# Two norms ahead of split products: the last squares and the mean accumulated on TensorE, the first tile in two pieces, fewer ScalarE steps, filler products in the waits

## The chip, the cores and the metric

One Trainium2 chip, all 8 cores. Every core runs the same program, on the same prompt, and keeps its own 128 prompt rows and its own one of 8 samples from the attention on. The metric is the device time of one execution in microseconds, that of the slowest core.

## What is computed

Two decoder layers for a prompt of 1024 tokens and 8 samples of 4 tokens, model width 1024. Layer 0 mixes with RWKV-7 and an S5 state space model, layer 1 with differential attention. Around the mixers, for each layer:

```python
h = rmsnorm(x, norm_mix) * (1 + sc_m) + sh_m
x = x + g_m * (mixer(h) @ w_out)
h = rmsnorm(x, norm_mlp) * (1 + sc_f) + sh_f
x = x + g_f * (square(relu(h @ w_up)) @ w_down)
# rmsnorm(x, g) = x * rsqrt(mean(x * x) + 1e-6) * g
```

All values are fp32. Shift `sh`, scale `sc` and gate `g` come from the condition, one set for the prompt, one for the sample of the core.

## The kernel before

Each engine has its own instruction stream, written out by hand. A step that others wait for is signalled with a name, as in `("h_ready", layer, w, k)`, and a waiting engine names it. Every instruction of VectorE and ScalarE is waited for by its own engine before the next begins (`do`).

Layout: activations are turned, features on partitions. `m.xT[:, k, :]` is tile k of 8, 128 features by T = 1028 columns, of which the first TP = 1024 are the prompt and the last 4 the sample. A matrix product fills a set of three PSUM banks with the columns `CHUNKS` = 0..342, 342..684, 684..1028. Two sets (banks 0 to 2 and 3 to 5) alternate; `set_done` says that TensorE has filled one, `set_free` that it has been read. Banks 6 and 7 lie outside the sets.

Split products: from the output projection of layer 0 to the value projection of layer 1, fp32 products are made of three rounded ones, high x high, low x high and high x low. ScalarE casts a weight item (1 MB, 256 output features of all 1024 inputs, or 256 inputs of a down projection) to `w_hi`, VectorE subtracts to get `w_lo` (`split_weights`). Two such pairs exist. When a pair is made, its ring slot is free (`weights_used`), and SyncE, whose queue holds all weight loads in the order of the items, issues the load of the item two places on. An item is 144 products: two tiles x 8 k steps x 3 kinds x 3 chunks for a projection with 8 k steps, eight tiles x 2 x 3 x 3 for a down projection.

Norm (0,1) stands between the output projection and the first MLP. Norm (1,0) stands between that MLP and the key projection. Each goes like this:

- VectorE adds a tile's product to `x` (`residual_tile` in two instructions, prompt columns 0..684 and 684..1024, then `residual` for the 4 sample columns). The tile is then `x_tile`.
- ScalarE squares the tile into one of two buffers `m.sq` (`square`), VectorE adds the square to `m.ssq` (`add_squares`), one tile behind the residual.
- After the eighth addition TensorE multiplies `m.ssq` with `m.mean1`, a matrix of 1/1024, in plain fp32 (`norm_sums`): the mean square, on every partition.
- ScalarE takes the logarithm of the three chunks, then exp(-0.5 ...) over all columns, which is `m.rstd` (`std`). Log and exponential each have their table loaded.
- For each k VectorE multiplies `x` by `rstd` into `m.sq`, ScalarE scales and shifts in place, once for the prompt and once for the 4 sample columns, and casts to `h_hi`, and VectorE subtracts to `h_lo` (`split_norm`, `h_ready`).
- TensorE starts the first item (`first_split_item`), which takes both tiles of it together and waits for `h_ready` k by k.

In norm (0,1) the weights of the four next items are split in between, behind tiles 1, 3, 5 and 7. In the MLP up and down projections of 16 groups alternate, with `x` updated after each group.

Of the kernel before, what the change touches and what calls it, by code (L numbers as in the profile page):

```python
# [40 lines left out]
TAIL = TP - 2 * CH  # L41
TILES = [(i * P, P) for i in range(TP // P)] + [(TP, NS)]
# [123 lines left out]
def weight_stream(w):  # L166
# [37 lines left out]
    "norm": "squares ssq sq_added std h_ready h_scaled h_hi y_hi y_split",  # L204
    "split": "w_hi w_split split_used hid_sq hid_hi",
    "tile": "x_tile set_done set_free relu hidden mixed weights_used z_scaled z_ready z_used z_copied",
# [213 lines left out]
class Memory:  # L420


    def __init__(self, nc, ctx):
# [62 lines left out]
        norm = work[:, BIG:BIG + 4 * T]  # L486
        self.sq = norm[:, 0:2 * T].rearrange("p (i t) -> p i t", i=2)
# [396 lines left out]
def tensor_program(nc, block, led, m):  # L884
# [4 lines left out]
    def _(pe):  # L889
# [38 lines left out]
        def first_split_item(n, src_hi, src_lo, ready):  # L928

            pe.wait_ge(*when("w_split", n))  # L930
            hi, lo = (w.rearrange("p (k c) -> p k c", k=KT) for w in (m.whi[m.pair(n)], m.wlo[m.pair(n)]))
            i = n_tile[0]
            n_tile[0] += 2
            for t in range(2):
                pe.wait_ge(*when("set_free", i + t - 2))
            for k in range(KT):
                pe.wait_ge(*when(*ready[k]))
                for t in range(2):
                    ts = slice(t * P, t * P + P)
                    for w, h, first, end in ((hi, src_hi, True, False), (hi, src_lo, False, False), (lo, src_hi, False, True)):  # L940
                        for c, (t0, t1) in enumerate(CHUNKS):
                            last = mm(banks[:, 3 * ((i + t) % 2) + c, 0:t1 - t0], w[:, k, ts], h[:, k, t0:t1],
                                      first and k == 0, end and k == KT - 1)
                    if k == KT - 1:
                        last.then_inc(*sig("pe", ("set_done", i + t), *([("split_used", n)] if t else [])))
# [252 lines left out]
        norm_sums((0, 1))  # L1198
# [18 lines left out]
        norm_sums((1, 0))  # L1217
# [583 lines left out]
def vector_program(nc, block, led, m):  # L1801
# [5 lines left out]
    def _(ve):  # L1807
# [67 lines left out]
        def add_squares(tag, k):  # L1875

            ve.wait_ge(*when("squares", tag, k))
            tt(m.ssq, m.ssq, m.sq[:, k % 2, :], ALU.add, ("sq_added", tag, k), *([("ssq", tag)] if k == KT - 1 else []))
# [23 lines left out]
        def split_norm(layer, w):  # L1902

            next_set()
            ve.wait_ge(*when("std", (layer, w)))
            for k in range(KT + 1):
                if k < KT:
                    if k >= 2:
                        ve.wait_ge(*when("h_hi", layer, w, k - 2))
                    tt(m.sq[:, k % 2, :], m.xT[:, k, :], m.rstd, ALU.mult, ("h_scaled", layer, w, k))  # L1910
                if k:
                    ve.wait_ge(*when("h_hi", layer, w, k - 1))
                    tt(m.hlo[:, k - 1, :], m.sq[:, (k - 1) % 2, :], m.hhi[:, k - 1, :], ALU.subtract,
                       ("h_ready", layer, w, k - 1))
# [101 lines left out]
        def residual_tile(k, gate):  # L2016
# [5 lines left out]
            stt(two, banks[:, s:s + 2, 0:CH], gate[:, 0:1], two, ALU.mult, ALU.add)  # L2022
            stt(x[:, 2 * CH:TP], banks[:, s + 2, 0:TAIL], gate[:, 0:1], x[:, 2 * CH:TP], ALU.mult, ALU.add)
            return n, x[:, TP:T], banks[:, s + 2, TAIL:TAIL + NS], gate[:, 1:2]
# [7 lines left out]
        for k in range(KT):  # L2032
            tile = residual_tile(k, m.modT[:, 0, G_M + k, :])
            residual(*tile, ("x_tile", (0, 1), k))
            if k >= 2:
                add_squares((0, 1), k - 1)
            if k == KT - 1:
                add_squares((0, 1), k)
            if k % 2:
                split_weights(AT_OUT[0] + k // 2 + 2)  # L2040
        split_norm(0, 1)

# [10 lines left out]
        def down(g):  # L2053

            final = g == N_GROUP - 1
            for k in range(KT):
                tile = residual_tile(k, m.modT[:, 0, G_F + k, :])
                residual(*tile, *([("x_tile", (1, 0), k)] if final else []))
                if final and k >= 2:
                    add_squares((1, 0), k - 1)  # L2060
# [17 lines left out]
        add_squares((1, 0), KT - 1)  # L2078
# [621 lines left out]
def scalar_program(nc, block, led, m, a):  # L2700
# [4 lines left out]
    def _(ac):  # L2705
# [78 lines left out]
        def roots(dst, step, **kw):  # L2784

            logs(dst, **kw)
            act(dst, dst, ACT.Exp, step, scale=-0.5)

# [7 lines left out]
        def squares(layer, w, between=None):  # L2796

            for k in range(KT):
# [3 lines left out]
            roots(m.rstd, ("std", (layer, w)), bias=m.eps[:, 0:1])  # L2802
# [267 lines left out]
        def split_norm(layer, w):  # L3070

            for k in range(KT):
                ac.wait_ge(*when("h_scaled", layer, w, k))
                u, G, sh = m.sq[:, k % 2, :], m.gain[:, layer, w, k, :], m.modT[:, layer, (SH_M, SH_F)[w] + k, :]
                for i, cols in enumerate((slice(0, TP), slice(TP, T))):
                    act(u[:, cols], u[:, cols], ACT.Identity, bias=sh[:, i:i + 1], scale=G[:, i:i + 1])
                cp(m.hhi[:, k, :], u, ("h_hi", layer, w, k))
# [6 lines left out]
        split_norm(0, 1)  # L3084

# [269 lines left out]
```

## Time and profile before

| | us |
|---|---|
| median of 3 timed runs | 2518.08 |
| lowest and highest of them | 2448.54, 2600.16 |
| the profiled execution, its own time | 2436.84 |
| its span, from the first to the last instruction of the slowest core (core 5) | 2435.1 |
| spans of all 8 cores | 2403.2 to 2435.1 |
| TensorE busy with products | 2178.1 (89%) |
| VectorE busy | 1171.0 (48%) |
| ScalarE busy | 718.0 (29%) |

The profile is one execution, seen on its slowest core. A duration of an instruction is from its start to its end; for a row of several it is the time that they cover together. An unrounded fp32 product leaves two records of TensorE, a rounded one leaves one. Matmul is TensorE's product, DVE is VectorE, ACT is ScalarE, SPq is the queue on which SyncE issues loads. Lines L891, L1815, L1821, L1824, L2714 and L2717 are helpers (`mm`, `tt`, `stt`, `cp`, `act` and ScalarE's `cp`), so an operation is told by its tiles. `work` holds `m.sq`, `m.ssq`, `m.rstd` and `h_lo`.

### The profile page before, as it was taken

The numbers are of one execution on the slowest core, as the hardware profiler recorded it, in microseconds if no ns is written. First come the engines' busy times: TensorE is split into PE (matmuls) and PEld (weight loads), VectorE is DVE, ScalarE is ACT, GpSimd is POOL, SyncE is SP. The second block draws the span as 40 slices with busy tenths as digits, with TensorE's granted clock in tenths as the row PEclk, the third lists the DMA queues.
The fourth block names the chain that finished last, engine by engine and source line by source line (L and its number), as shares of the span: only waits on it lengthen the run. The fifth ranks groups of instructions, "written<-read, shape, count | busy, mean of one in ns | idle before, by whom it ended". The sixth has DMA issues, their size and how long they took to land.

```text
span 2435.1 us, 45645 instructions; the slowest of 8 cores (2403.2 to 2435.1 us)
## 1 busy us (share of the span) xinstructions
PE 2178.1 (89%) x19645; PEld 1881.5 (77%) x19645; DVE 1171.0 (48%) x2214; ACT 718.0 (29%) x1295; POOL 71.8 (3%) x130
## 2 busy tenths in 40 slices
PE   6899898888888987797999999999999799967897
PEld 4555665656566876597999999999999798845797
DVE  3235554555554877434544544544556710163412
ACT  4423442444343223314312112111112521142200
POOL 1000000000000300000000000000000000022000
PEclk8898998988888989898999999999999899987898
DMA  9210210302322220031111111111111011234695
GB/s 282 77 35 19 82 34 19 114 19 78 117 90 88 73 88 19 18 122 35 35 52 35 52 53 35 51 54 35 38 67 35 18 35 36 70 122 165 193 280 168
DMA packets 150284, 185.10 MB, mean 76 GB/s; under 512 B 4410, under 2 KB 138961, under 8 KB 149828
## 3 DMA queue, kind: packets, MB, share of 16 engines
q1 hardware_dynamic: 142712, 162.06, 21.1%
q0 software_dynamic: 6480, 19.48, 2.4%
q8 instruction: 156, 2.56, 0.4%
q10 hardware_dynamic: 892, 0.65, 0.1%
q14 instruction: 44, 0.36, 0.1%
HBM read 176.02 MB, written 6.14 MB: 75 GB/s over the span
## 4 chain that ended last, share of the span: by engine, by line
PE 71%; DVE 13%; issue 8%; ACT 6%; DMA 1%; ACTq 1%; another core or an unknown queue 0%; DVEq 0%; POOL 0%; SPq 0%; POOLq 0%
PE banks L891 69%; PE banks L895 3%; DVE x_buffer L1821 3%; DVE work L1815 3%; DVE mix_buffer L1815 2%; DVE w_lo L1815 2%; DVE work L1821 1%; ACT work L2714 1%; DMA weight_ring<-in_diff_w_qkv 1%; ACT L2714 1%; ACT h_buffer L2714 1%; ACT x_buffer L2714 1%; ACT work L2717 1%; ACTq L2727 1%; DVE work L1824 0%
## 5 line engine op out<-in xcount | busy, mean ns | idle before, releaser
L1821 DVE SCALAR_TENSOR_TENSOR x_buffer<-banks,modT,x_buffer 128x684 f32<-128x684 f32 (+2 forms) x408 | 234.5, 575 | 137.1 <-PE banks L891 125.5
L891 PE MATMUL banks<-h_hi,w_hi 128*128 128x342 f32 (+1 forms) x1152 | 247.2, 323 | 22.4 <-DVE h_lo L1815 19.6
L891 PE MATMUL banks<-h_buffer,weight_ring 128*128 128x342 f32 (+1 forms) x672 | 235.2, 485 | 16.4 <-ACT h_buffer L2714 10.2
L891 PE MATMUL banks<-h_lo,w_hi 128*128 128x342 f32 (+1 forms) x1152 | 246.4, 322 | 0.0
L891 PE MATMUL banks<-h_hi,w_lo 128*128 128x342 f32 (+1 forms) x1152 | 246.0, 322 | 0.0
L891 PE MATMUL banks<-work 64*64 64x64 f32 (+5 forms) x3584 | 203.5, 267 | 34.4 <-DVE work L1821 7.1
L1815 DVE TENSOR_TENSOR work<-work 128x64 f32<-128x64 f32 (+6 forms) x184 | 103.5, 562 | 257.3 <-ACT work L2714 252.2
L891 PEld LDWEIGHTS banks<-h_hi,w_hi 128*128 128x128 f32 x1152 | 195.6, 190 | 25.6 <-issue 25.6
L891 PEld LDWEIGHTS banks<-work 64*64 64x64 f32 (+4 forms) x3584 | 146.9, 141 | 87.7 <-issue 33.4
L891 PEld LDWEIGHTS banks<-h_lo,w_hi 128*128 128x128 f32 x1152 | 195.9, 191 | 0.0
L891 PEld LDWEIGHTS banks<-h_hi,w_lo 128*128 128x128 f32 x1152 | 195.8, 190 | 0.0
L891 PEld LDWEIGHTS banks<-h_buffer,weight_ring 128*128 128x128 f32 x672 | 125.0, 198 | 81.4 <-issue 31.9
L891 PE MATMUL banks<-hidden_hi,w_hi 128*128 128x342 f32 (+1 forms) x768 | 164.5, 322 | 6.9 <-DVE x_buffer L1821 6.9
L2717 ACT CAST w_hi<-weight_ring 128x2048 fp32r<-128x2048 f32 x44 | 83.9, 1908 | 278.0 <-PE banks L891 267.4
L891 PE MATMUL banks<-hidden_lo,w_hi 128*128 128x342 f32 (+1 forms) x768 | 163.6, 321 | 0.0
L2714 ACT ACTIVATE work<-banks 128x684 f32<-128x684 f32 (+5 forms) x118 | 59.6, 505 | 350.3 <-PE banks L891 347.3
L891 PE MATMUL banks<-hidden_hi,w_lo 128*128 128x342 f32 (+1 forms) x768 | 162.8, 320 | 0.0
L1815 DVE TENSOR_TENSOR w_lo<-weight_ring,w_hi 128x2048 fp32r<-128x2048 f32 x44 | 100.9, 2292 | 117.4 <-ACT w_hi L2717 116.8
L2717 ACT COPY work<-banks 128x128 f32<-128x128 f32 (+8 forms) x224 | 76.0, 339 | 227.3 <-PE banks L891 161.5
L891 PEld LDWEIGHTS banks<-hidden_hi,w_hi 128*128 128x128 f32 x768 | 128.2, 189 | 11.5 <-DVE x_buffer L1821 11.3
L891 PEld LDWEIGHTS banks<-hidden_hi,w_lo 128*128 128x128 f32 x768 | 130.3, 189 | 0.0
L891 PEld LDWEIGHTS banks<-hidden_lo,w_hi 128*128 128x128 f32 x768 | 129.5, 188 | 0.0
(297 smaller groups left out, 3270.2 us busy)
## 6 DMA issues: line engine op xcount, KB each, us to landing
weight_ring<-in_w_ada SPq DMA_DIRECT2D x48, 1024.0 KB, 6.3
weight_ring<-in_w_up SPq DMA_DIRECT2D x32, 1024.0 KB, 5.5
weight_ring<-in_w_down SPq DMA_DIRECT2D x32, 1024.0 KB, 5.8
weight_ring<-in_diff_w_qkv SPq DMA_DIRECT2D x12, 1024.0 KB, 4.9
weight_ring<-in_w_out SPq DMA_DIRECT2D x8, 1024.0 KB, 7.5
weight_ring<-in_w_in_ab SPq DMA_DIRECT2D x12, 512.0 KB, 6.3
x_spill<-x_buffer SPq DMA_DIRECT2D x1, 4112.0 KB, 23.4
x_buffer<-x_spill SPq DMA_DIRECT2D x1, 4112.0 KB, 13.6
```

Of the source, the lines that this page charges most:

```text
L891: return nc.tensor.matmul(out, lhsT, rhs, start=start, stop=stop)
L895: return nc.tensor.transpose(out, in_, m.ident[0:k, 0:k])
L1815: do(v.tensor_tensor(out, x, y, op), *steps)
L1821: do(v.scalar_tensor_tensor(out=out, in0=x, scalar=s, in1=y, op0=o1, op1=o2), *steps)
L2714: do(nc.scalar.activation(out, x, f, bias=bias, scale=scale, **kw), *steps)
L2717: do(nc.scalar.copy(out, x), *steps)
L2727: ac.dma_start(dst, src).then_inc(*sig("actdma", step, by=16))
```

## The change

It touches norms (0,1) and (1,0) and the first split item behind each.

- VectorE adds only squares 1 to 6 to `ssq`. The eighth square stays in `m.sq` and is multiplied with `mean1` itself, into the same banks as `ssq`. The addition of square 6 is put ahead of the residual of the last tile.
- The last square, the logarithm and the root are made in two pieces, columns 0..684 and 684..1028 (`PARTS`). The first square piece starts after the first instruction of the last residual (`x_part`). The logarithm's table is loaded ahead of the last square.
- `split_norm`: VectorE multiplies by gain and root in one instruction, ScalarE adds the shift and rounds to `h_hi` in one instruction, VectorE adds the shift again and subtracts `h_hi`. The sample columns of all eight tiles are done at once in a buffer of their own (`m.hs`). k = 0 goes in two pieces, and the first item takes chunks 0 and 1 of k = 0 before chunk 2.
- TensorE issues products that nothing reads, into bank 7 (`keep_busy`): five rounded ones of 512 columns ahead of the sums, three unrounded ones behind them, two more when the first piece of the root is ready.
- In norm (0,1) the fourth split of weights goes behind `split_norm`.

```diff
+PARTS = [(0, 2 * CH), (2 * CH, T)]
@@ first_split_item (TensorE)
+            norm = ready[0][0] == "h_ready"
             for k in range(KT):
-                pe.wait_ge(*when(*ready[k]))
-                for t in range(2):
+                for chunks in (((0, 1), (2,)) if norm and k == 0 else ((0, 1, 2),)):
+                    pe.wait_ge(*(when(*ready[k], chunks[0] // 2) if norm and k == 0 else when(*ready[k])))
+                    for t in range(2):
...
+        def keep_busy(n, lhs, rhs):
+
+            for _ in range(n):
+                mm(banks[:, 7, 0:512], lhs, rhs)
+
+        def split_norm_sums(tag):
+
+            n = n_tile[0]
+            n_tile[0] += 1
+            keep_busy(5, m.hhi[:, 0, 0:P], m.hhi[:, 0, 0:512])
+            pe.wait_ge(*when("set_free", n - 2))
+            pe.wait_ge(*when("ssq", tag))
+            for c, (t0, t1) in enumerate(CHUNKS):
+                mm(banks[:, 3 * (n % 2) + c, 0:t1 - t0], m.mean1[:, :], m.ssq[:, t0:t1], True, False)
+            for c, (t0, t1) in enumerate(CHUNKS):
+                if c != 1:
+                    pe.wait_ge(*when("squares", tag, KT - 1, c // 2))
+                last = mm(banks[:, 3 * (n % 2) + c, 0:t1 - t0], m.mean1[:, :], m.sq[:, 1, t0:t1], False, True)
+                if c:
+                    last.then_inc(*sig("pe", ("set_part", n, c // 2), *([("set_done", n)] if c == 2 else [])))
+            keep_busy(3, m.mean1[:, :], m.xT[:, 0, 0:512])
+            pe.wait_ge(*when("std", tag, 0))
+            keep_busy(2, m.mean1[:, :], m.xT[:, 0, 0:512])
@@ split_norm (VectorE)
+            def scaled(k, cols, *step):
+
+                cols = slice(*cols)
+                stt(m.sq[:, k % 2, cols], m.xT[:, k, cols], gain[:, k, 0:1], m.rstd[:, cols], ALU.mult, ALU.mult,
+                    ("h_scaled", layer, w, k, *step))
+
+            def low(k, cols, *step):
+
+                cols = slice(*cols)
+                ve.wait_ge(*when("h_hi", layer, w, k, *step))
+                stt(m.hlo[:, k, cols], m.sq[:, k % 2, cols], shift[:, k, 0:1], m.hhi[:, k, cols], ALU.add, ALU.subtract,
+                    ("h_ready", layer, w, k, *step))
+
+            ve.wait_ge(*when("std", (layer, w), 0))
+            scaled(0, prompt[0], 0)
+            ve.wait_ge(*when("std", (layer, w), 1))
+            scaled(0, prompt[1], 1)
+            tt(m.hs[:, :, :], m.xT[:, :, TP:T], mid(m.rstd[:, TP:T], KT), ALU.mult)
+            tt(m.hs[:, :, :], m.hs[:, :, :], rep(gain[:, :, 1], NS), ALU.mult)
+            tt(m.hs[:, :, :], m.hs[:, :, :], rep(shift[:, :, 1], NS), ALU.add, ("h_few", layer, w, 0))
+            low(0, prompt[0], 0)
+            scaled(1, (0, TP))
+            ve.wait_ge(*when("h_few", layer, w, 1))
+            tt(m.hlo[:, :, TP:T], m.hs[:, :, :], m.hhi[:, :, TP:T], ALU.subtract)
+            low(0, prompt[1], 1)
+            for k in range(1, KT):
+                if k + 1 < KT:
+                    scaled(k + 1, (0, TP))
+                low(k, (0, TP))
@@ norm (0,1) (VectorE)
         for k in range(KT):
-            tile = residual_tile(k, m.modT[:, 0, G_M + k, :])
+            if k == KT - 1:
+                add_squares((0, 1), k - 1)
+            tile = residual_tile(k, m.modT[:, 0, G_M + k, :], *([("x_part", (0, 1))] if k == KT - 1 else []))
             residual(*tile, ("x_tile", (0, 1), k))
...
-            if k % 2:
+            if k % 2 and k < KT - 1:
                 split_weights(AT_OUT[0] + k // 2 + 2)
         split_norm(0, 1)
+        split_weights(AT_OUT[0] + KT // 2 + 1)
@@ squares (ScalarE)
+            act(m.eps[:, 3:4], m.eps[:, 0:1], ACT.Ln)
+            ac.wait_ge(*when("sq_added", tag, KT - 3))
+            for i, (t0, t1) in enumerate(PARTS):
+                ac.wait_ge(*when("x_tile" if i else "x_part", tag, *([KT - 1] if i else [])))
+                act(m.sq[:, 1, t0:t1], m.xT[:, KT - 1, t0:t1], ACT.Square, ("squares", tag, KT - 1, i))
+            n, s = next_set()
+            ac.wait_ge(*when("set_part", n, 0))
+            act(m.rstd[:, 0:2 * CH].rearrange("p (c t) -> p c t", c=2), banks[:, s:s + 2, 0:CH], ACT.Ln, bias=m.eps[:, 0:1])
+            ac.wait_ge(*when("set_part", n, 1))
+            act(m.rstd[:, 2 * CH:T], banks[:, s + 2, 0:T - 2 * CH], ACT.Ln, ("set_free", n), bias=m.eps[:, 0:1])
+            for i, (t0, t1) in enumerate(PARTS):
+                act(m.rstd[:, t0:t1], m.rstd[:, t0:t1], ACT.Exp, ("std", tag, i), scale=-0.5)
@@ split_norm (ScalarE)
+            def high(k, cols, *step):
+
+                ac.wait_ge(*when("h_scaled", layer, w, k, *step))
+                act(m.hhi[:, k, cols], m.sq[:, k % 2, cols], ACT.Identity, ("h_hi", layer, w, k, *step),
+                    bias=m.modT[:, layer, (SH_M, SH_F)[w] + k, 0:1])
+
+            high(0, slice(0, 2 * CH), 0)
+            high(0, slice(2 * CH, TP), 1)
+            ac.wait_ge(*when("h_few", layer, w, 0))
+            cp(m.hhi[:, :, TP:T], m.hs[:, :, :], ("h_few", layer, w, 1))
+            for k in range(1, KT):
+                high(k, slice(0, TP))
```

## Rows read from the trace of the kernel before

**Rows 1.** The page: the span.

```profile
span 2435.1 us, 45645 instructions; the slowest of 8 cores (2403.2 to 2435.1 us)
```

**Rows 2.** Stretches of TensorE: from:to, length, busy (records), granted clock, DMA share, GB/s.

```profile
1030.70:1032.70 2.00, 0.00 (x0) 1.00 0.00 0
1033.10:1036.50 3.40, 3.40 (x14) 0.50 0.38 131
...
1144.50:1149.00 4.50, 4.42 (x15) 0.50 0.00 0
...
1887.50:1889.80 2.30, 0.05 (x1) 1.00 0.00 0
1889.80:1893.10 3.30, 0.00 (x0) 0.50 0.00 0
...
2032.00:2034.10 2.10, 0.01 (x1) 1.00 0.00 0
2034.20:2036.00 1.80, 1.80 (x16) 1.00 0.00 0
```

**Rows 3.** Timeline through norm (0,1): start, length, engine, operation, [idle before].

```profile
1126.59 1.79 DVE L1821 SCALAR_TENSOR_TENSOR x_buffer<-banks,modT,x_buffer 128x684 f32<-128x684 f32 x3 [8.34 <-PE banks L891]
1128.42 2.49 DVE L1815 TENSOR_TENSOR work<-work 128x1028 f32<-128x1028 f32 x2
...
1130.97 3.80 PE L891 MATMUL banks<-work,mean 128*128 128x342 f32 x6 [4.48 <-DVE work L1815]
...
1133.88 0.37 SPq L704 DMA_DIRECT2D weight_ring<-in_w_up  x1
1134.86 1.71 ACT L2714 ACTIVATE work<-banks,eps 128x342 f32<-128x342 f32 x3 [1.89 <-PE banks L891]
1136.58 1.28 ACT L2714 ACT_TABLE_LOAD   x1
1137.88 1.06 ACT L2714 ACTIVATE work<-work 128x1028 f32<-128x1028 f32 x1
...
1140.37 1.66 ACT L2714 ACTIVATE work<-work,modT,gain 128x1024 f32<-128x1024 f32 x2 [1.43 <-DVE work L1815]
...
1143.21 1.23 DVE L1815 TENSOR_TENSOR h_lo<-work,h_hi 128x1028 fp32r<-128x1028 f32 x1 [1.68 <-ACT h_hi L2717]
```

**Rows 4.** The chain that ended last, in order of time: start, length, what.

```profile
1057.94 68.55 PE banks L891 x432
...
1144.58 25.04 PE banks L891 x144
...
1906.68 24.64 PE banks L891 x144
```

**Rows 5.** Timeline of VectorE at the end of the MLP, ahead of norm (1,0).

```profile
1887.54 1.23 DVE L1815 TENSOR_TENSOR work<-work 128x1028 f32<-128x1028 f32 x1
...
1888.80 1.80 DVE L1821 SCALAR_TENSOR_TENSOR x_buffer<-banks,modT,x_buffer 128x684 f32<-128x684 f32 x3
```

**Rows 6.** Groups by form, busy us and mean ns; last, TensorE's timeline before the output projection.

```profile
L1821 DVE SCALAR_TENSOR_TENSOR x_buffer<-banks,modT,x_buffer 128x684 f32<-128x684 f32 x136 | 126.5, 930 | 127.5 <-PE banks L891 125.5
...
L1821 DVE SCALAR_TENSOR_TENSOR h_buffer<-h_buffer,work 128x1024 f32<-128x1024 f32 x8 | 10.3, 1284 | 0.3
...
L1815 DVE TENSOR_TENSOR work<-work 128x32 f32<-128x32 f32 x37 | 7.3, 197 | 3.7 <-ACT work L2714 2.5
L2714 ACT ACTIVATE x_buffer<-x_buffer 128x512 f32<-128x512 f32 x40 | 25.2, 630 | 0.9
...
L2714 ACT ACTIVATE work<-work,vecT 128x512 f32<-128x512 f32 x8 | 5.8, 722 | 0.3
...
1024.75 5.93 PE L891 MATMUL banks<-x_buffer,weight_ring 128*128 128x344 f32 x20
```

**Rows 7.** Timeline of ScalarE in the norm after the attention: a square, then a logarithm.

```profile
2288.78 0.42 ACT L2714 ACTIVATE mix_buffer<-x_own 128x264 f32<-128x264 f32 x1 [3.18 <-DVE x_own L1815]
2290.07 0.37 ACT L2714 ACTIVATE mix_buffer<-banks,eps 128x132 f32<-128x132 f32 x1 [0.87 <-PE banks L891]
```

More of the change, by code:

```diff
@@ L203 @@
              "mod_sums mod_copied mod_turned mod_biased ident_made",
-    "norm": "squares ssq sq_added std h_ready h_scaled h_hi y_hi y_split",
+    "norm": "squares ssq sq_added std h_ready h_scaled h_hi y_hi y_split x_part h_few",
     "split": "w_hi w_split split_used hid_sq hid_hi",
-    "tile": "x_tile set_done set_free relu hidden mixed weights_used z_scaled z_ready z_used z_copied",
+    "tile": "x_tile set_done set_part set_free relu hidden mixed weights_used z_scaled z_ready z_used z_copied",
     "mix_in": "lora_ready sg_ready lw_ready lwa_done lwa_made s0_in sout_out rwkv_done vecs_made",
@@ L935, in first_split_item @@
                 pe.wait_ge(*when("set_free", i + t - 2))
+            norm = ready[0][0] == "h_ready"
             for k in range(KT):
-                pe.wait_ge(*when(*ready[k]))
-                for t in range(2):
[L939 to L945, printed above, removed]
+                for chunks in (((0, 1), (2,)) if norm and k == 0 else ((0, 1, 2),)):
+                    pe.wait_ge(*(when(*ready[k], chunks[0] // 2) if norm and k == 0 else when(*ready[k])))
+                    for t in range(2):
+                        ts = slice(t * P, t * P + P)
+                        for w, h, first, end in ((hi, src_hi, True, False), (hi, src_lo, False, False),
+                                                 (lo, src_hi, False, True)):
+                            for c in chunks:
+                                t0, t1 = CHUNKS[c]
+                                last = mm(banks[:, 3 * ((i + t) % 2) + c, 0:t1 - t0], w[:, k, ts], h[:, k, t0:t1],
+                                          first and k == 0, end and k == KT - 1)
+                        if k == KT - 1:
+                            last.then_inc(*sig("pe", ("set_done", i + t), *([("split_used", n)] if t else [])))
         def split_item(n, tiles, kts, src_hi, src_lo, ready=None):
@@ L1877, in add_squares @@
             ve.wait_ge(*when("squares", tag, k))
-            tt(m.ssq, m.ssq, m.sq[:, k % 2, :], ALU.add, ("sq_added", tag, k), *([("ssq", tag)] if k == KT - 1 else []))
+            last = KT - 1 if tag == (0, 0) else KT - 2
+            tt(m.ssq, m.ssq, m.sq[:, k % 2, :], ALU.add, ("sq_added", tag, k), *([("ssq", tag)] if k == last else []))
         for k in range(1, KT):
@@ L1904, in split_norm @@
             next_set()
[L1905 to L1914, printed above, removed]
+            gain, shift = m.gain[:, layer, w, :, :], m.modT[:, layer, (SH_M, SH_F)[w]:(SH_M, SH_F)[w] + KT, :]
+            prompt = ((0, 2 * CH), (2 * CH, TP))
+            def scaled(k, cols, *step):
[23 more added lines that the diff above has]
+                low(k, (0, TP))
         def split_weights(n):
@@ L2796, in squares @@
         def squares(layer, w, between=None):
-            for k in range(KT):
+            tag = (layer, w)
+            for k in range(KT - 1):
                 square(layer, w, k)
```

32 lines of the change are left out of this document (12 added, 20 removed).

## The prediction

> **What bounds the kernel now.** I read the span first [rows 1], then the table of stretches with the granted clock [rows 2], then the engines' timeline through the two norms [rows 3, 5], the chain that ended last [rows 4], and prices by form [rows 6]. The chain lies on TensorE nearly everywhere in the split-product stages: 432 products of 342 to 344 columns in one unbroken piece of 68.55 us, 0.159 us each [rows 4]. It leaves TensorE for long at two places only, and these are the two norms that the change rewrites. Norm (0,1) stands before the first MLP: the last output product ends at 1057.94 + 68.55 = 1126.49 and the next split product starts at 1144.58, 18.1 us later. Norm (1,0) stands before the key and value products: products end at 1887.55 [rows 2] and begin again at 1906.68 [rows 4], 19.1 us later. All else in those waits is one line of dependent work: residual of the last tile, two additions of squares, three products with `mean1`, three logs, a table load, the exponential, a multiplication, two scaling steps, a cast, a subtraction [rows 3]. No second engine is late: so a microsecond off this line comes off the span, until the next product waits for something else.
>
> The waits have a second price. TensorE falls from its 2.4 GHz level to the 1.2 GHz level 2.3 us after it goes idle [rows 2], so the three `mean1` products take 3.80 us instead of 1.78 (three at 0.593: 20 records, which are ten products of the same unrounded kind, take 5.93 us [rows 6]), and the next item starts at the low level for 4.5 us [rows 2]. The item of 144 products takes 25.04 and 24.64 us [rows 4] where 144 x 0.159 is 22.9.
>
> **The change, norm (0,1).** Times count from the end of the products, T = 1126.49.
>
> Before: residual 0.1 to 1.9, additions to 4.4, sums 4.5 to 8.3, logs 8.4 to 10.1, table load and exponential to 12.5, multiplication to 13.8, scaling and cast to 16.6, subtraction to 18.0, product at 18.1 [rows 3].
>
> After, step by step. (a) The last square starts when the first 684 columns of the residual are in, at T + 0.1 + 0.93 [rows 6]. ScalarE costs 0.630 for 512 columns and 1.064 for 1028 [rows 3, 6], 0.84 ns a column, so 684 cost 0.775 and 344 cost 0.49: the pieces end near T+1.9 and T+2.5. (b) Beside this TensorE runs five fillers of 512 columns. I take 0.159 x 512/342 = 0.24 each, since both operands are rounded as those of the split products are; at the price of unrounded products it would be 0.593 x 512/344 = 0.88 each. So the fillers end at T+1.2, at worst at T+4.4. (c) The additions are off the path: six squares are summed on VectorE while the last tile is multiplied, and the seventh is added by TensorE. The three products with `ssq` end at T+3.0, those with the last square at T+4.2 (two chunks) and T+4.8. (d) The log of 684 columns costs the 0.57 of a 342-column log plus 342 x 0.83 ns, 0.85, the second 0.57: T+5.1 and T+5.7. The load of the log's table is issued before the last square, where ScalarE has nothing to do, and in a later norm squares and log follow each other with no load between them [rows 7], so they share a table. Then 1.28 for the other table and 0.775 for the exponential: first piece at T+7.8, second at T+8.3. (e) VectorE multiplies by gain and root in one instruction, 0.93 for 684 columns: T+8.8. (f) ScalarE adds the shift and rounds in one instruction: 0.722 for 512 columns with an operand pointer [rows 6], 0.87 for 684, T+9.7; this stands for two steps of 1.66 in sum and a cast behind them [rows 3]. (g) VectorE meanwhile has queued the second piece (0.57) and three steps on 32 columns (0.20 each [rows 6]), which delay the subtraction to T+10.1; with its 0.93 the first product starts near T+11.1, 7.0 earlier.
>
> The first k step is not fed to the end. Behind the subtraction VectorE has the next full multiplication (1.28 [rows 6]), the few columns and the second piece; then multiplication 2 and subtraction 1, so k = 1 is ready some 4.7 us after the first product, when 18 products x 0.159 = 2.9 are over: a hole of 1.7 to 1.9. From there a k step costs VectorE 2 x 1.28 + 0.06 = 2.6 and ScalarE 0.722 + 512 x 0.83 ns = 1.15, under the 2.9 of TensorE. The item ends 4.8 + 7 x 2.86 = 24.8 after its start, T+35.9, against 1169.62 - T = 43.1 before: **7.2 us less**.
>
> **Norm (1,0).** Here VectorE is already late when the products end: it does the addition of square 5 at 1887.54 and the residual of the last tile at 1888.80 [rows 5]. The addition of square 6 is moved ahead of that residual, which starts 1.26 later, at 1890.06; its first piece ends at 1891.0, the square at 1891.8. The `ssq` products wait from 1888.7 for the addition (1890.04), and end at 1891.9; the sums of the first two chunks end at 1893.1. The rest as above: log 1894.0 and 1894.6, load 1895.9, first root 1896.7, first product 1900.0, item end 1924.8 against 1906.68 + 24.64 = 1931.3: **6.5 us less**.
>
> **What is moved or added beside it.** One split of weights goes behind norm (0,1). Its slot's refill, issued at 1133.88 [rows 3], then leaves some 24 us later, and everything behind it on SyncE's queue with it; it is wanted three items of 22.9 us on, so it costs nothing; without that cover it would cost its landing time. The split is a cast and a subtraction of 2048 columns, 1.9 and 2.3 by the prices per column (0.83 ns on ScalarE, 1.04 on VectorE, each with about 0.2). VectorE is done with the norm near T+29, the split near T+32, and the item before it ends at T+35.9: cover of 4 us. The three fillers behind the sums (fp32, 0.88 each) end at T+7.4, before the root; the two behind the first root end at T+9.6, before the first product. They cost nothing at the high level. At the low level they do (rival A). Everything after an item follows it; in the MLP and value stages loads are issued when a slot is freed, so they move with it.
>
> The Trainium skill (VectorE: DVE Perf Modes, "The TRN2 errata") speaks against the pieces: each instruction on SBUF pays a fixed latency, so small tiles should be avoided. This trace shows such a term: 0.197 for 32 columns on VectorE. By that rule the pieces would cost two to three fixed terms on each engine; by the rows they are paid behind the first piece, and only the three small steps (0.3) reach the path.
>
> **Sum.** 7.2 + 6.5 = 13.7. The profiled execution took 2436.84 (span 2435.1), so 2423.1, a ratio of 0.9944. Three timed runs of the same kernel lie at 2448.54, 2518.08 and 2600.16: the profiled one is 3.2% under their median. Put on the median: 2518.08 x 0.9944 = **2504**.
> Bounds: fillers at 0.88 take back 3.2 and 1.8, leaving 8.7; a clock lost in the hole of the first k step takes about 1.9 each (3.4 us at half speed), leaving 9.9. Upward, no hole at all gives 3.6 more, 17.3. I stay at 13.7, since the split operands are those of the 0.159 row. For the hole rows point both ways: after an idle 2.05 us the clock fell for 3.4 us, after one of 2.1 us in the value stage it stayed [rows 2]; the hole is shorter than both.
>
> **Rivals.** A: the clock falls in spite of the fillers. Then the six sums take 3.80 + 3.80 instead of 3.56, the root comes 3.3 us later, and the fp32 fillers, now 1.75 each, stand ahead of the first product: sums end at T+8.8, three fillers at T+14.1, two at T+17.6, 0.5 before the old start (0.2 in norm (1,0)), and the item starts at the low level as now. Nothing that counts is left, 2436 for this execution. For it: the fall after 2.05 us with short idle pieces. Against: the longest idle ahead of the sums is 1.4 us in norm (1,0), none in (0,1). Chance 0.2. The Trainium skill (TensorE: Matmul & The Clock Gate, "A second HAM failure mode") says that short idles between groups of products make the clock swing; that is this rival.
> B: one gain is lost behind the norm, because the moved split or the loads of the key weights are late. It decides once a k step costs VectorE or ScalarE more than TensorE's 2.86 us, instead of 2.6, by enough to use up the cover of 4 us. Half is kept: 2430. Nothing in the rows speaks for it. Chance 0.1.
> C, slower: the half-rate clock holds on through the first item, because its feeding has holes. The item then takes 144 x 0.286 = 41.2 instead of 25, minus the 0.3 of rival A: 16 each, 2469. It decides at 4.5 + 2 x 0.3 = 5.1 us of low level in the item; the row shows 4.5 with products in stock all the time [rows 2]. Chance 0.04.
> D: the change does not do what it says, since square and log do not share a table, and two loads come back on the path: 2.6 each, 2428. Chance 0.04.
>
> **How the numbers follow.** Forecast 0.62, A 0.2, B 0.1, C and D 0.04 each. All lie between 2419 and 2469 for this execution, ratios 0.993 to 1.013. What the range must hold is not they but the spread of the runs: 2448.54 to 2600.16 for one program. Low end: a median that sits as low as the profiled execution with the full gain, 2436.84 - 17.3 and a little under, 2416. High end: 2560, which leaves out a median as high as the highest run with its ratio (2585). Two per cent, 49 us, is about what a measurement of this kernel tells from no change, and no case reaches it: within 0.96, faster 0.02, slower 0.02, both for the spread.
>
> **What would show it.** In the profile after: first split product 11 us after the last one in norm (0,1) and 12.4 in (1,0); three `mean1` products in 1.8 us; granted clock 1.00 across both waits; VectorE 2.6 us per k step; item 24.8 us; a hole of 1.7 in its second k step. Wrong: a granted clock of 0.50 in the waits, a table load between square and log, or a wait for the weights at the end of the item.

## The result, and the profile after

Over 39 runs of each kernel the median went from 2434.78 to 2420.10 us; the ratio is 0.9935, 95% interval 0.9922 to 0.9948, and the profiled execution took 2415.18 us. Some runs of either kernel are several per cent longer, with a lower clock on the cores of one die; the ratio leaves them out, a median of all runs does not, and the table's row for cores 4 to 7 alone leaves out four cores of such a die. The three runs of the kernel before that were known ahead of the prediction (2448.54, 2518.08 and 2600.16 us) are among its 39, of which the lowest took 2426.14 us.

The change makes the kernel 0.65% faster. The forecast of the change, a ratio of 0.9944, lies inside the interval. The number that it was turned into, 2504 us, is above the median of both kernels. The two profiled executions differ by 21.7 us, more than the forecast 13.7; where the rest comes from is said below, with the distances.

The profile after is seen on core 2, whose T (end of the last product ahead of norm (0,1)) is 1119.71. The timeline through norm (0,1), start, length, engine, operation, [idle before], without TensorE's weight loads, to be held against [rows 3]:

```profile
1119.55 1.32 PE L893 MATMUL banks<-h_hi 128*128 128x512 f32 x5
1119.82 1.80 DVE L1851 SCALAR_TENSOR_TENSOR x_buffer<-banks,modT,x_buffer 128x684 f32<-128x684 f32 x3 [7.07 <-PE banks L893]
1120.71 3.62 PE L893 MATMUL banks<-work,mean 128*128 128x342 f32 x12
1120.86 1.33 ACT L2769 ACTIVATE work<-x_buffer 128x684 f32<-128x684 f32 x2 [7.98 <-DVE x_buffer L1851]
1123.85 1.41 ACT L2769 ACTIVATE work<-banks,eps 128x684 f32<-128x684 f32 x2 [1.65 <-PE banks L893]
1124.17 2.74 PE L893 MATMUL banks<-x_buffer,mean 128*128 128x512 f32 x6
1125.28 1.28 ACT L2769 ACT_TABLE_LOAD   x1
1126.58 1.29 ACT L2769 ACTIVATE work<-work 128x684 f32<-128x684 f32 x2
1127.40 1.99 PE L893 MATMUL banks<-x_buffer,mean 128*128 128x512 f32 x4 [0.49 <-ACT work L2769]
1127.45 1.54 DVE L1851 SCALAR_TENSOR_TENSOR work<-x_buffer,gain,work 128x684 f32<-128x684 f32 x2 [5.84 <-ACT work L2769]
1128.48 1.48 ACT L2769 ACTIVATE h_hi<-work,modT 128x684 fp32r<-128x684 f32 x2 [0.60 <-DVE work L1851]
...
1129.70 0.93 DVE L1851 SCALAR_TENSOR_TENSOR h_lo<-work,modT,h_hi 128x684 fp32r<-128x684 f32 x1
...
1130.78 0.55 PE L893 MATMUL banks<-h_hi,w_hi 128*128 128x342 f32 x2 [1.39 <-DVE h_lo L1851]
...
1135.49 0.74 PE L893 MATMUL banks<-h_hi,w_hi 128*128 128x342 f32 x3 [1.44 <-DVE h_lo L1851]
```

What to see: the first split product starts (1130.78) at T+11.07 instead of T+18.09. Six sums with the mean (12 records) take 3.62 us, where three took 3.80. No table load stands between the square at 1120.86 and the logarithm. The last row is the second k step: TensorE waits 1.44 us for its operand.

TensorE's stretches after, columns as in [rows 2]: its clock is at the 2.4 GHz level (1.00) in both waits and in the items behind them. Before, it fell to the 1.2 GHz level (0.50) inside the waits and stayed there for the start of the item.

```profile
1119.80:1130.70 10.90, 9.09 (x27) 1.00 0.00 0
1130.80:1135.40 4.60, 3.25 (x18) 1.00 0.01 2
1135.50:1155.60 20.10, 20.10 (x126) 1.00 0.06 17
1873.50:1876.10 2.60, 1.13 (x5) 1.00 0.00 0
1876.10:1886.20 10.10, 8.32 (x22) 1.00 0.00 0
1891.00:1911.00 20.00, 19.99 (x126) 1.00 0.07 21
```

The timeline into norm (1,0), T = 1873.48, to be held against [rows 5]. The addition of square 6 now follows that of square 5 directly (x2 in the first row), and the last residual starts behind it; the sums wait for it, 1.47 us behind the first fillers. The first split product is at T+12.83.

```profile
1873.46 2.49 DVE L1845 TENSOR_TENSOR work<-work 128x1028 f32<-128x1028 f32 x2
...
1875.99 1.79 DVE L1851 SCALAR_TENSOR_TENSOR x_buffer<-banks,modT,x_buffer 128x684 f32<-128x684 f32 x3
1876.10 3.76 PE L893 MATMUL banks<-work,mean 128*128 128x342 f32 x12 [1.47 <-DVE work L1845]
...
1879.38 1.41 ACT L2769 ACTIVATE work<-banks,eps 128x684 f32<-128x684 f32 x2 [1.01 <-PE banks L893]
...
1886.31 0.55 PE L893 MATMUL banks<-h_hi,w_hi 128*128 128x342 f32 x2 [1.40 <-DVE h_lo L1851]
```

The chain that ended last shows the rest of each first item, the seven k steps behind the hole, in one piece, against 25.04 and 24.64 us for the whole item [rows 4]:

```profile
1135.49 20.20 PE banks L893 x126
...
1891.01 20.20 PE banks L893 x126
```

**Two distances.** A difference of 1 us is 0.04% of a run and no timing of whole runs shows it. A distance between two products of TensorE does: in the changed kernel D1 below lies within 0.02 us on all eight cores and D2 within 0.07. So each kernel below is judged by two distances, read on all 8 cores of one profiled execution: D1, from T to the first product of the first down projection (two items behind norm (0,1)), and D2, from the end of the products ahead of norm (1,0) to the first product of the value projection (four items behind it). Also the start of the first split product. Median of the cores; where they differ, their range. "First fillers" are the five ahead of the sums, "late fillers" the three and two behind them; "the hole" is the wait of TensorE ahead of the second k step.

| kernel | start (0,1) | D1 | start (1,0) | D2 |
|---|---|---|---|---|
| before | 18.1 | 66.08 (66.05 to 66.51) | 19.13 to 19.25 | 112.2 (112.13 to 112.54) |
| changed | 11.07 | 58.90 | 12.82 | 106.12 |
| no fillers | 10.42 | 58.25 (one core 58.71) | 12.83 (one 14.46) | 106.51 (one 108.34) |
| no first fillers | 10.42 | 58.25 | 12.83 (one 14.46) | 106.13 (one 107.70) |
| no late fillers | 11.07 | 59.54 (one 59.06) | 12.82 | 106.12 |
| more late fillers | 11.68 | 58.90 | 13.44 | 106.12 |
| few fillers | 10.42 | 58.25 (cores 4 to 7), 58.85 to 59.02 (0 to 3) | 12.82 | 106.5 (cores 4 to 7), 106.13 (0 to 3) |
| fillers alone | 16.30 | 62.23 | 17.44 | 108.84 |
| sum on VectorE | 11.45 to 12.87 | 59.23 to 60.71 | 15.0 to 15.25 | 108.5 |
| the same, filled | 11.47 | 59.30 | 13.86 | 107.17 |
| old norm steps | 13.80 | 62.1 (61.04 to 62.18) | 15.55 | 108.4 |
| whole tiles (cores 4 to 7) | 14.09 | 60.00 | 16.48 | 107.88 |
| early subtraction | 10.42 | 58.48 | 12.82 | 106.36 |
| few columns on GpSimd | 10.16 | 57.99 | 12.56 | 105.86 |

The change is worth 66.08 - 58.90 = 7.2 us at norm (0,1) and 112.2 - 106.12 = 6.1 at norm (1,0), 13.3 together. On the median before that is a ratio of 0.9945, inside the interval. Between the two stretches, from the end of D1 to the last product ahead of norm (1,0), all cores of both kernels take 694.9 to 695.0 us, so the moved split and its later load cost nothing there. What varies lies outside: T is anywhere from 1102 to 1126 us and the time behind D2 from 424 to 438 us, in one execution of one kernel. Of the 21.7 us between the two profiled executions 6.8 are such a difference in T (1126.48 on core 5, 1119.71 on core 2).

### The profile page after: what moved, and what is told of

It reads as the page before. It is cut to its first block, busy times and chain, and to the rows that moved or that the text cites. A ratio compares the mean times of both kernels' runs of the same rounds, so it can differ in the third digit from the quotient of the medians.

```text
span 2413.4 us, 45713 instructions; the slowest of 8 cores (2392.8 to 2413.4 us)
## 1 busy us (share of the span) xinstructions
PE 2184.4 (91%) x19687; PEld 1885.8 (78%) x19687; DVE 1172.8 (49%) x2224; ACT 695.2 (29%) x1269; POOL 72.1 (3%) x130
## 4 chain that ended last, share of the span: by engine, by line
PE 72%; DVE 13%; issue 7%; ACT 6%; DMA 1%; ACTq 1%; DVEq 0%; POOL 0%; POOLq 0%
PE banks L893 70%; PE banks L897 3%; DVE x_buffer L1851 3%; DVE work L1845 2%; DVE mix_buffer L1845 2%; DVE w_lo L1845 2%; DVE work L1851 2%; ACT work L2769 1%; ACT L2769 1%; ACT h_buffer L2769 1%; ACT x_buffer L2769 1%; DMA weight_ring<-in_diff_w_qkv 1%; ACT work L2772 1%; DVE h_buffer L1845 1%; DVE work L1854 0%
## 5 line engine op out<-in xcount | busy, mean ns | idle before, releaser
L893 PE MATMUL banks<-mix_buffer,work 64*64 64x64 f32 (+1 forms) x1632 | 111.8, 253 | 22.1 <-ACT h_buffer L2769 11.8
```

The costliest lines, as they stand in the source:

```text
L893: return nc.tensor.matmul(out, lhsT, rhs, start=start, stop=stop)
```

## The experiments

Only a part of each edit is shown. Runs 2, 3, 6, 7, 10 and 12 were executed once, run 4 and run 9 twice: they have no ratio, and only their distances are read.

**1. No fillers.** Is it the fillers that earn the gain?

```diff
-            keep_busy(5, m.hhi[:, 0, 0:P], m.hhi[:, 0, 0:512])
...
-            keep_busy(3, m.mean1[:, :], m.xT[:, 0, 0:512])
-            pe.wait_ge(*when("std", tag, 0))
-            keep_busy(2, m.mean1[:, :], m.xT[:, 0, 0:512])
```

> The changed kernel without its ten filler products in either norm. T is the end of the last split product ahead of the norm; in the changed kernel the next split product starts at T+11.1 and T+12.8 and the first item ends at T+36.0 and T+37.7. Theory F (the fillers earn their place by holding the clock): the granted clock falls 2.3 us after TensorE goes idle, so in norm (1,0) the sums, which wait for VectorE until T+2.5, run at the low level, the root is 2 to 3 us later, and both items start at the low level; items end 3 us later in sum or more, the run is longer by 3 to 6 us (0.1 to 0.25%). Theory S (the fillers earn nothing, the rest of the change does all of it): in norm (0,1) the sums start at T instead of T+1.2, the root comes 1.1 us earlier, the low level of the first k step hides in the hole before the second, and the item ends at T+35 to T+36; norm (1,0) loses at most 1 us; the run is the same within 1 us. I expect S in norm (0,1) and F in norm (1,0): ends near T+35.5 and T+41.

Ratio to the kernel before 0.9976 (0.9932 to 1.0020): the timing can't tell. The distances can: D1 is 0.65 us *shorter* than with the fillers, D2 0.4 longer, on one core of eight 2.2. On seven cores 13.5 us of the gain are there without a single filler, on the eighth 11.2. TensorE's stretches on core 2, T = 1121.43 (columns as before), and the product rows of norm (0,1):

```profile
1125.50:1128.00 2.50, 0.00 (x0) 1.00 0.00 0
1128.00:1131.80 3.80, 0.00 (x0) 0.50 0.00 0
1131.80:1134.00 2.20, 2.14 (x8) 0.50 0.00 0
```

```profile
1131.86 0.91 PE L893 MATMUL banks<-h_hi,w_hi 128*128 128x342 f32 x2 [6.45 <-DVE h_lo L1847]
...
1136.56 0.75 PE L893 MATMUL banks<-h_hi,w_hi 128*128 128x342 f32 x3 [0.30 <-DVE h_lo L1847]
```

The clock does fall, and the first k step runs at the low level; but it has until 1136.5, when VectorE has the second ready, so the hole shrinks from 1.44 to 0.30 and the item loses nothing. The 0.65 is the sums, which no longer stand behind five fillers. My expectation for norm (1,0), D2 3 us longer, missed: the sums start 2.6 us after T, and on seven cores of eight the clock was still up. On the eighth it was not: the sums took 5.39 us instead of 3.76 and the first product came at T+14.46. D1 is less settled than this run alone shows, as run 12 will say.

**2. The first fillers, and 3. the late ones, by themselves.** The same lines, taken out in part.

> The changed kernel without the five rounded fillers ahead of the sums; the five unrounded ones behind them stay. Theory F: without them the idle ahead of the sums in norm (1,0) grows from 1.5 to 2.5 us and the clock falls as it did in the kernel before, the three products with the mean take 3.4 us or more instead of 1.8 and the first product starts at T+14 or later instead of T+12.8. Theory S: the later fillers hold the clock alone, T+12.8 stays. For both: in norm (0,1) the sums start at T instead of T+1.2, so the first product starts at T+10.0 instead of T+11.1 and the item ends 1.1 us earlier, near T+34.9.

> The changed kernel without the five unrounded fillers behind the sums; the five ahead of them stay. TensorE is then idle from T+4.8 to T+11.1. Theory F: the clock falls about 2.3 us into that idle, the item starts at the 1.2 GHz level for 3 to 4.5 us, and ends 2 us later in each norm (T+38, T+39.7). Theory S: the first k step at the low level takes 5.2 us instead of 2.9, which is what the hole before the second step is long anyway (its end at T+16.3 against T+15.8), so the item ends only 0.3 to 1.5 us later, T+36.3 to T+37.5 in norm (0,1).

Without the first five, D1 is 0.65 shorter (I had 1.1: the sums now wait for the square, not for the fillers), D2 unchanged on seven cores; on one the clock fell ahead of the sums and D2 is 1.6 longer. Without the late ones D1 is 0.64 longer and D2 the same. So in norm (0,1) the first fillers delay and the late ones repair; in (1,0) the first ones are an insurance against a fall that came on one core in eight, in this run and in run 1.

**4. More late fillers.** Does the item's end follow its start?

```diff
-            keep_busy(2, m.mean1[:, :], m.xT[:, 0, 0:512])
+            keep_busy(5, m.mean1[:, :], m.xT[:, 0, 0:512])
```

> The changed kernel with five unrounded fillers instead of two behind the first piece of the root. They end 2.6 us later, at T+12.3 in norm (0,1), 1.2 us after the first product could start. Theory H (the hole before the second k step covers what delays the start): the first product starts 1.1 to 1.3 us later, the hole shrinks from 1.4 to about 0.3, and the item ends at T+36.0 as in the changed kernel, within 0.2. Rival theory (the item's end follows its start): it ends 1.1 to 1.3 us later, T+37.2.

The start came 0.6 us later (I had 1.1 to 1.3), the hole shrank from 1.44 to 0.69 (I had 0.3), and the medians of D1 and D2 did not move by 0.01. So theory H holds, with a smaller delay than it named. The end of the first item hangs on VectorE's line to the second k step.

**5. Fillers alone**, on the kernel before: 18, 4 and 5 of them, to span its longer waits.

```diff
+            keep_busy(18, m.hhi[:, 0, 0:P], m.hhi[:, 0, 0:512])
+            norm_sums(tag)
+            keep_busy(4, m.mean1[:, :], m.xT[:, 0, 0:512])
+            pe.wait_ge(*when("std", tag))
+            keep_busy(5, m.mean1[:, :], m.xT[:, 0, 0:512])
```

> The kernel before with fillers and nothing else of the change: 18 rounded ones ahead of the sums, 4 unrounded ones behind them, 5 when the root is ready, in both norms. Theory F (the half-rate level is a large part of what the norms cost): sums in 1.8 us instead of 3.8, the first item in 22.9 instead of 25; from the last product ahead of the norm to the first down product 62.0 us instead of 66.1, in norm (1,0) to the first value product 108.3 instead of 112.2; 8 us in all, ratio 0.9967. Theory S (fillers are worth little because the wait is too long for them): the clock falls anyway, or the fillers stand in the way, 0 to 3 us in all.

Ratio 0.9968 (0.9942 to 0.9993). D1 3.85 and D2 3.4 us shorter, 7.2 in all; theory F had 8. The chain on core 6: the sums and both items of 144 products, 25.04 and 24.64 us before [rows 4].

```profile
1128.70 23.02 PE banks L891 x144
...
1875.18 2.01 PE banks L891 x6
...
1887.00 23.02 PE banks L891 x144
```

So fillers alone give 7.2 of 13.3, and the rest of the change without fillers gives 13.5. The two overlap: once the wait is short, there is little low level left to avoid, and most of what is left falls into the hole.

**6. The sum on VectorE.** The last square is added in two pieces and one set of products is made with the mean.

```diff
+                tt(m.ssq[:, t0:t1], m.ssq[:, t0:t1], m.sq[:, 1, t0:t1], ALU.add, ("ssq_part", tag, i))
...
-                mm(banks[:, 3 * (n % 2) + c, 0:t1 - t0], m.mean1[:, :], m.ssq[:, t0:t1], True, False)
```

> The changed kernel with the last square added to the sum on VectorE, in two pieces, and only the sum multiplied with the mean on TensorE: the accumulation on TensorE undone, all else kept. Theory P (the accumulation is worth what it takes off VectorE's line): in norm (0,1) the addition of the first piece (0.87 us) takes the place of the wait of TensorE for its own earlier products, so nothing changes, 58.9 us to the first down product; in norm (1,0), where VectorE is late, the root comes 0.65 us later, 106.8 us to the first value product instead of 106.1. Rival: the accumulation saves a whole addition and a pass in each norm, 1.2 us each lost here.

Both expectations missed: D2 2.4 longer, D1 0.4 to 1.8. The stretches of core 5, norm (1,0), and the sums:

```profile
1860.20:1863.30 3.10, 0.00 (x1) 0.96 0.00 0
1863.30:1867.50 4.20, 4.20 (x8) 0.62 0.00 0
```

```profile
1863.30 3.53 PE L893 MATMUL banks<-work,mean 128*128 128x342 f32 x6 [4.30 <-DVE work L1842]
```

The products with `ssq` had kept TensorE at work while ScalarE squared. Without them it is idle for 4.3 us, the clock falls, and three sums take 3.5 us. That is a reading, so the next run tests it. In norm (0,1) four cores have D1 59.3 and four 60.7, with the same program.

**7. The same, filled**: the edit of run 6, with 12 and 22 first fillers instead of 5.

> The changed kernel with the last square added on VectorE (as in the run before with that edit, 59.3 to 60.7 us to the first down product and 108.5 to the first value product), but with 12 rounded fillers ahead of the sums in norm (0,1) and 22 in norm (1,0), up to the time at which the sums can start. Theory P (without the accumulation TensorE was idle for 3 us and more ahead of the sums, and the loss came from the low level): the first product starts at T+11.1 and T+13.4, 58.9 and 106.7 us to the markers. Rival (the additions on VectorE themselves cost it): 59.3 to 60.7 and 108.5 stay.

D1 59.30 and D2 107.17 on all cores. The fillers end before the sums can start (TensorE still waits 0.42 us for VectorE in norm (1,0) on core 0), and three sums take 1.97 us:

```profile
1869.11 1.97 PE L893 MATMUL banks<-work,mean 128*128 128x342 f32 x6 [0.42 <-DVE work L1842]
```

Of the 2.4 us that D2 had lost, 1.35 came from the clock; 1.05 (0.4 in D1) is the addition itself, where I had put 0.65 and 0.

**8. The old norm steps** behind the root: one multiplication, two scalings and a cast, a subtraction, and with them k = 0 in one piece.

```diff
-                stt(m.sq[:, k % 2, cols], m.xT[:, k, cols], gain[:, k, 0:1], m.rstd[:, cols], ALU.mult, ALU.mult,
+                    tt(m.sq[:, k % 2, :], m.xT[:, k, :], m.rstd, ALU.mult, ("h_scaled", layer, w, k))
...
+                    act(u[:, cols], u[:, cols], ACT.Identity, bias=sh[:, i:i + 1], scale=G[:, i:i + 1])
+                cp(m.hhi[:, k, :], u, ("h_hi", layer, w, k))
```

> The changed kernel with the steps of the kernel before behind the root: VectorE multiplies by the root over all 1028 columns, ScalarE scales and shifts twice and casts, VectorE subtracts; the first k step in one piece. Sums, root in two pieces and fillers stay. Theory P (the chain's length sets the start, the clock adds to it): the first product of norm (0,1) starts at T+13.6 instead of T+11.1 with TensorE idle for 3.9 us ahead of it, so the item starts at the low level: 61.5 us to the first down product instead of 58.9, and 108.7 to the first value product instead of 106.1, 5 us in all, ratio to the kernel before 0.9965. Rival (the hole before the second k step gives back what the fused steps gain, since the old steps have no hole): 59.4 and 106.6, 1 us in all.

D1 62.1 and D2 108.4: 3.2 and 2.3 us are lost, 5.5 in all, the largest loss of these runs. Four runs are too few for an interval. The chain of core 0 shows why, and TensorE's stretches with it:

```profile
1123.30 1.25 ACT work L2747
...
1125.00 1.06 ACT h_hi L2750
...
1127.52 25.46 PE banks L893 x144
```

```profile
1123.50:1127.40 3.90, 0.00 (x0) 0.84 0.00 0
1127.50:1131.00 3.50, 3.48 (x12) 0.50 0.00 0
```

The start is 2.7 later, the item is fed without a hole, but it starts at the low level and takes 25.46. So the 5.5 is not the price of the old steps alone. An unbroken item at the high level took 23.02 (run 5); my estimate is that with the clock held the item would end at T + 13.80 + 23.02 = T+36.8, 0.8 us behind the changed kernel, and the other 2.4 of D1 are the low level. By that estimate the rival was near the truth and the fused steps are worth little by themselves; no run with enough late fillers shows it.

**9. Whole tiles**: the last square, the root and k = 0 in one piece, five late fillers instead of two behind the root.

```diff
-PARTS = [(0, 2 * CH), (2 * CH, T)]
+PARTS = [(0, T)]
```

> The changed kernel with the two pieces undone: the last square, the root and the first k step whole, five instead of two fillers behind the root so that the clock holds. Theory P (the pieces win a start, and the hole takes most of it back): the first product starts near T+13.6 instead of T+11.1, the second k step is ready near T+16.2 instead of T+15.8, so it follows without a hole, and the first down product comes 59.3 us after T instead of 58.9; norm (1,0) likewise 106.6. Rival (the pieces are worth the start that they win): 61.4 and 108.6.

The start is 3.0 and 3.7 us later, D1 1.1 and D2 1.8. So the pieces keep a third to a half of the start that they win; the hole takes the rest. Between the two expectations, nearer to P, which had left out that the sums now wait for the whole square. On core 5:

```profile
1122.38 2.00 PE L893 MATMUL banks<-work,mean 128*128 128x342 f32 x6 [0.24 <-ACT work L2766]
...
1133.33 0.72 PE L893 MATMUL banks<-h_hi,w_hi 128*128 128x342 f32 x3 [0.46 <-DVE h_lo L1851]
```

**10. An early subtraction** (with no first fillers in norm (0,1), so D1 is to be held against 58.25): can the hole be closed by order alone?

```diff
+            low(1, (0, TP))
+            scaled(2, (0, TP))
+            for k in range(2, KT):
```

> The changed kernel without the first five fillers in norm (0,1) alone, and with VectorE subtracting tile 1 ahead of multiplying tile 2. Theory P (the hole before the second k step is VectorE's line, and the third step is ready no sooner than before): 58.25 - 0.2 = 58.05 us to the first down product, 105.9 to the first value product; the second k step starts 0.9 us earlier, a new hole of 0.6 opens ahead of the third. Rival (the hole is all there is to gain): 57.3 and 105.2.

It cost 0.23 us in both. The second k step starts earlier, but VectorE now waits for ScalarE, and the third step pays:

```profile
1127.38 1.28 DVE L1852 SCALAR_TENSOR_TENSOR h_lo<-work,modT,h_hi 128x1024 fp32r<-128x1024 f32 x1 [0.52 <-ACT h_hi L2772]
...
1132.68 0.58 PE L893 MATMUL banks<-h_hi,w_hi 128*128 128x342 f32 x2 [0.82 <-DVE h_lo L1852]
```

**11. Few columns on GpSimd** (with no first fillers in norm (0,1)): three small steps off VectorE's line.

```diff
-            tt(m.hs[:, :, :], m.xT[:, :, TP:T], mid(m.rstd[:, TP:T], KT), ALU.mult)
+            do(nc.gpsimd.tensor_tensor(m.hs[:, :, :], m.xT[:, :, TP:T], mid(m.rstd[:, TP:T], KT), ALU.mult))
```

> The changed kernel without the first five fillers in norm (0,1), and with the three small steps on the sample columns moved from VectorE to GpSimd. Theory P (the item's end hangs on VectorE's line up to the second k step): 0.66 us come off that line in each norm, 57.6 us to the first down product (58.25 without the first fillers alone) and 105.45 to the first value product (106.1). Rival (GpSimd takes over 1 us for each small step, and ScalarE, which rounds their result ahead of tile 1, waits): nothing or a loss, 58.3 to 60 and 106.1 to 108. Against the kernel before the ratio is 0.9935 to 0.9945.

The shortest distances of all, 57.99 and 105.86 on all cores within 0.1, 1.2 us under the changed kernel in sum; 0.65 of that is the missing first fillers of norm (0,1). The ratio of 0.9962 (0.9927 to 0.9997) can't show it. Of the 0.66 us taken off VectorE's line only 0.26 came out in each norm, since VectorE then waits 0.45 us for ScalarE; on core 5:

```profile
1117.50 0.93 DVE L1859 SCALAR_TENSOR_TENSOR h_lo<-work,modT,h_hi 128x684 fp32r<-128x684 f32 x1 [0.45 <-ACT h_hi L2774]
```

**12. Few fillers**: five ahead of the sums of norm (1,0), no other.

> The changed kernel with five rounded fillers ahead of the sums of norm (1,0) and none anywhere else: the fewest that the runs without some of them allow. Theory H (each filler that matters either bridges the wait for VectorE in norm (1,0), or is hidden by the hole): 58.25 us to the first down product, 106.1 to the first value product on every core. Rival (both groups are needed together): 59.5 or more, and 107.7 or more on some cores.

Neither theory holds on any core. Cores 4 to 7 have D1 58.25, as expected, and D2 106.5 instead of 106.1. Cores 0 to 3, whose stretch between D1 and D2 takes the same 694.9 to 695.0 us, have D2 106.13, as expected, and D1 58.85 to 59.02. The start of the item is the same on all (T+10.42). What differs is how long the low level lasts behind it; in norm (0,1), core 0 and then core 4:

```profile
1132.30:1137.30 5.00, 5.00 (x18) 0.50 0.01 2
```

```profile
1121.20:1124.20 3.00, 3.00 (x11) 0.51 0.00 0
1124.50:1125.80 1.30, 1.08 (x7) 1.00 0.01 6
```

On core 4 the first k step gets back to the high level in time and still waits 0.27 us for the second; on core 0 it doesn't, the hole is gone and 0.65 us are lost. The third run, with the same edit in norm (1,0), had D2 106.12 on all its cores. So without late fillers the hole hides all of the low level or all but 0.3 to 0.8 us of it, and nothing in these runs says which it will be. With them, and without the first five (run 2), D1 was 58.25 on all eight cores: the shortest distances that repeat, without moving steps to GpSimd, are that D1 and the changed kernel's D2: first fillers in norm (1,0) alone, late ones in both. That kernel was run only with another edit on top (10 and 11).

## Why the prediction was right and where it was wrong

**Wrong: the last step of the sum.** "Put on the median: 2518.08 x 0.9944 = 2504." That is 84 us above the measured 2420.1 and 69 above the median before, as if the change cost 2.8%, where the working has a gain of 0.56%. The median of three runs was taken for the kernel's own, although the profiled execution was 3.2% under it and the lowest of the three 2.8%. 39 runs put the kernel before at 2434.78, next to its profiled execution (2436.84). The ratio on that base gives 2421.1; measured are 2420.1. The range went wrong with it: its low end held the result by 4 us only, and its 140 us above it were spread of runs, not doubt about the change. With three values 6% apart and a profile below them all, the low values were the ones that two independent readings supported.

**Right: norm (0,1).** First product T+11.1, measured T+11.07; item end T+35.9, measured 35.98 (1155.69 on core 2); gain 7.2, measured 7.2. The steps between agree too, so this is not luck: fillers end at T+1.2 as forecast, the logarithm starts at T+4.1 (forecast 4.2), the exponential at T+6.9 (7.0), the first multiplication at T+7.7 (7.8). The fused steps took 0.93 us for 684 columns and 1.28 for 1024, as read from other rows; behind the hole the other seven k steps run unbroken, so VectorE's 2.6 us a step feeds them; the square needs no table of its own; the moved split cost nothing. One slip there did no harm: VectorE was done with the norm at T+30.2, not T+29, and the split at T+33.2, which left 2.8 us of cover instead of 4.

**Norm (1,0): the place right, a term too small.** Gain 6.5, measured 6.1; start T+12.4, measured T+12.8. From the end of the last addition to the first logarithm I had 3.1 us, and it took 3.4 (1875.95 to 1879.38): TensorE begins 0.15 after the addition, and the logarithm begins 3.28 after that, where five products of 0.593 make 2.97.

**The hole**: 1.7 to 1.9 forecast, 1.44 measured. The second k step started 4.71 us after the first, as forecast (4.7); it was the first step's 18 products that took 3.27 instead of 2.9. The hole's weight was undervalued: it decides the end of the item, so the start is worth little by itself (experiments 4 and 9).

**Fillers.** That they keep the clock up and cost nothing on the path was half right: the clock was 1.00, but the first five cost 0.65 us in norm (0,1). The bound of 0.88 us for each of them did not come: five took 1.32 us, 0.24 each and 0.12 on top. The other bound, a clock lost in the hole, was put at 1.9 us each from 3.4 us at half speed; that makes 1.7, and it did not come either.

**Rivals.** A did not come, and its price, with fillers running at the low level, stays untested. What a fall costs without fillers is known: behind the sums 0 to 0.8 us in a norm (experiments 1, 3 and 12), ahead of them about 2 us on the one core where it came (experiments 1 and 2). "Nothing that counts is left" does not hold for it. B did not come: the second item behind norm (0,1) took 22.9 us, unbroken. C and D did not come. The rule of the Trainium skill against small tiles (VectorE: DVE Perf Modes, "The TRN2 errata") holds in its premise, 0.19 us for 32 columns; the two pieces still paid 1.1 and 1.8 us (experiment 9). Of the three small steps 0.26 us reached the path (experiment 11), where the prediction had 0.3.

## What to carry to other kernels

A filler is worth the low level that it avoids, less what it delays, and a shorter wait may leave little to avoid: measure the change without it, on all cores, since what a fall costs can differ from core to core. Where a long piece of work starts step by step, cost the moment at which the second step is ready, not only the start. And a ratio from a trace belongs on the base that most runs share: before multiplying by a median of three, see whether the profile and the lowest run speak for another.

## What the runs showed that I had not expected

- Work that is there for its result also holds the clock: the accumulation of the sums did so, and undoing it cost 1.35 us in norm (1,0) by the clock alone.
- The distances D1 and D2 repeat within 0.1 us on eight cores where TensorE does not fall to the low level, and spread by up to 1.9 us where it does.
- At the same start of the item, TensorE stayed at the low level for 5.0 us on one core and 3.0 to 3.3 on another (experiment 12), and with that the item ended 0.65 us apart.
- GpSimd took 0.24 to 0.54 us for an operation on 32 columns (experiment 11) where VectorE takes 0.19.
